# Hybrid decoder trunk: filler products beneath stick-breaking issued as whole tiles of eight

### What does this kernel compute?

```python
for l in range(DEPTH):                       # DEPTH = 2
    h = rmsnorm(x, norm_g[l])
    proj = einsum('bsd,de->bse', h, w_in[l])  # q,k,v,z of every branch, and the gate logits
    ...
    # stick-breaking attention, per block of queries and of keys
    z = einsum('bhqd,bhkd->bhqk', q, k) * scale
    log_stay = where(causal, log_sigmoid(-z), 0)
    after = cumsum(log_stay, reverse=True) - log_stay
    w = where(causal, exp(log_sigmoid(z) + after), 0)
    o_sb = (w @ v) * silu(sb_z)
    ...
    gates = sigmoid(gate_logits + b_gate[l])
    merged = gates[0]*(o_sb@w_br_sb) + gates[1]*(o_dn@w_br_dn) + gates[2]*(o_rt@w_br_ret) + gates[3]*(o_mem@w_br_mem)
    x = x + merged @ w_out[l]
return rmsnorm(x, final_norm_g)
```

### What was edited?

A tile of eight products over the depth becomes one piece, where it was two pieces of four; a v tile becomes one piece, where it was two. The duration that the planner assumes for a piece doubles accordingly. The pieces of y tiles, the instructions, their number and their operands stay the same.

```diff
             for what, w, tc, it in jobs:
                 yield ("pe", [], 1, None, 0.3)
                 p = product()
-                halves = (range(0, 4), range(4, 8))
+                halves = (range(0, 8), )
                 if what == "y":
                     halves = (range(0, w["rows"]), )
                 if what == "v":
-                    halves = (range(0, 2), range(2, 4))
+                    halves = (range(0, 4), )
                 for ks in halves:
                     if ks is not halves[0]:
                         yield ("pe", [], 0, None, 0.3)
                     u = P.unit("f_mm", what=what, l=l, w=w, tc=tc, p=p, ks=ks, first=ks is halves[0], last=ks is halves[-1], it=it)
-                    P.est("pe", 1.8 if what == "v" else 0.27 * len(ks), [p["free"]], p["mm"])
+                    P.est("pe", 3.6 if what == "v" else 0.27 * len(ks), [p["free"]], p["mm"])
```

### What did one profiled run look like?

How to read it: one execution, slowest core, us unless ns; L and a number is a source line. 1 busy time by engine, 2 the same in 40 slices (tenths; PEclk the granted TensorE clock), 3 DMA queues, 4 the chain that set the end, 5 groups by cost and what they waited for, 6 DMA issues and landing times.

```text
span 3934.5 us, 58080 instructions; the slowest of 8 cores (3923.7 to 3934.5 us)
## 1 busy us (share of the span) xinstructions
PE 2844.4 (72%) x18696; PEld 1308.8 (33%) x18696; DVE 2259.0 (57%) x3482; ACT 1893.3 (48%) x2533; POOL 766.9 (19%) x842
## 2 busy tenths in 40 slices
PE   3777755888888857658767777568888887756854
PEld 1344431333333323323223444223333333323321
DVE  3977645566666564434377866456666655533422
ACT  3555322689988411232155542238988962032211
POOL 1644220101123200001045522100102331100100
PEclk9977555899999977669887765679999998866876
DMA  5622010101010211003453300111101011100233
GB/s 149 161 71 71 7 44 0 49 28 38 20 37 26 65 42 27 19 17 88 151 167 103 87 18 1 43 32 30 38 23 41 22 44 55 46 1 19 61 98 107
DMA packets 347018, 211.11 MB, mean 54 GB/s; under 512 B 10096, under 2 KB 325744, under 8 KB 346736
## 3 DMA queue, kind: packets, MB, share of 16 engines
q1 hardware_dynamic: 346736, 207.39, 18.5%
HBM read 190.59 MB, written 16.78 MB: 53 GB/s over the span
## 4 chain that ended last, share of the span: by engine, by line
PE 41%; DVE 18%; issue 18%; ACT 14%; DMA 4%; POOL 3%; DVEq 0%; POOLq 0%; SPq 0%; ACTq 0%; PEldq 0%
PE zz L2343 6%; PE ps L2458 4%; DVE s_dacc L1759 3%; PE zz L2364 3%; DVE s_rden L1895 3%; DVE s_eg L2022 3%; PE zz L2356 3%; ACT s_ez L1660 2%; PE zz L2097 2%; PE zz L2105 2%; PE zz L2426 2%; ACT s_spb L1662 2%; PE zz L2430 1%; DMA s_xt<-xT 1%; PE zz L2348 1%
## 5 line engine op out<-in xcount | busy, mean ns | idle before, releaser
L1379 POOL CAST s_wb<-s_wst 128x1024 bf16<-128x1024 f32 (+3 forms) x326 | 334.6, 1040 | 1787.4 <-DVEq L1286 577.5
L2458 PE MATMUL ps<-s_hT,s_wb 128*128 128x512 bf16 x1792 | 464.4, 390 | 9.3 <-DVEq L1286 9.3
L2022 DVE TENSOR_TENSOR s_eg<-s_ez,s_eg 128x1024 bf16<-128x1024 f32 (+2 forms) x288 | 346.2, 1211 | 58.0 <-ACT s_eg L1669 50.5
L1662 ACT ACTIVATE s_spb<-s_ez,s_oneb 128x1024 bf16<-128x1024 f32 (+2 forms) x320 | 326.4, 1020 | 10.5
L1759 DVE SCALAR_TENSOR_TENSOR s_dacc<-s_dxin,s_dncw,s_dacc 128x512 f32<-128x512 f32 x288 | 305.5, 1073 | 33.4 <-ACT s_dacc L1519 26.5
L1660 ACT ACTIVATE s_ez<-zz 128x1024 f32<-128x1024 f32 (+2 forms) x320 | 283.6, 886 | 69.8 <-PE zz L2418 69.1
L1669 ACT ACTIVATE s_eg<-zz 128x1024 bf16<-128x1024 f32 (+2 forms) x288 | 271.1, 946 | 82.2 <-PE zz L2430 79.1
L2343 PE MATMUL zz<-s_hT,s_wb 128*128 128x512 bf16 x1024 | 248.0, 386 | 22.3 <-POOLq L1286 15.3
L2458 PEld LDWEIGHTS ps<-s_hT,s_wb 128*128 128x128 bf16 x1792 | 158.8, 99 | 221.0 <-issue 80.9
L2134 PE MATMUL zz<-s_hT,s_wb 128*128 128x512 bf16 x784 | 197.9, 402 | 36.6 <-POOL s_wb L1379 31.5
L2016 DVE TENSOR_TENSOR s_Ts<-s_Ts,s_spb 128x1024 bf16<-128x1024 bf16 (+3 forms) x256 | 166.9, 652 | 91.0 <-ACT s_spb L1662 84.6
(11 more groups left out here) (327 smaller groups left out, 5365.1 us busy)
## 6 DMA issues: line engine op xcount, KB each, us to landing
s_wst<-w_in SPq DMA_DIRECT2D x252, 512.0 KB, 4.0
s_xt<-xT SPq DMA_DIRECT2D x8, 2048.0 KB, 12.3
s_wst<-w_out SPq DMA_DIRECT2D x16, 512.0 KB, 4.9
x_mid<-s_xt SPq DMA_DIRECT2D x4, 2048.0 KB, 7.8
s_xt<-x_mid SPq DMA_DIRECT2D x4, 2048.0 KB, 12.6
outT<-s_xt SPq DMA_DIRECT2D x4, 2048.0 KB, 7.8
s_wst<-w_mem_kv SPq DMA_DIRECT2D x8, 512.0 KB, 4.1
s_wst<-w_br_dn SPq DMA_DIRECT2D x16, 256.0 KB, 2.6
```

The lines of the kernel that those rows point to most:

```text
L1379: pool.tensor_copy(out=wbp[w["slot"] % 4][:, 0:r, 0:n], in_=wst[i % 3][:, 0:r, 0:n]).then_inc(SE("w_cast"), 1)
L1662: act.activation(out=spb[i][:, :, cs], in_=ez[u["n"] % 3][:, :, cs], func=AF.Ln, bias=oneb[:, 0:1], scale=1.0)._wait_ge(*S_(u["ez"])).then ...
L2022: dve.tensor_tensor(out=w, in0=ez[u["n"] % 3][:, :, cs], in1=w, op=ALU.mult)._wait_ge(*S_(u["eg"])).then_inc(SE("sb_wv"), 1)
L2458: i = pe.matmul(b[:, :], lhsT=wb(w)[:, k, :], rhs=src[:, k, tsl(u)], start=(k == 0), stop=(k == n - 1))
```

### How long did it take before?

| what | value |
|---|---|
| timed runs, us | 3939.08, 4089.22, 4131.7 |
| profiled execution: its time / its span, us | 3936.0 / 3934.5 |
| spans of the cores in it, us | 3923.7 to 3934.5 |
| TensorE (PE) busy | 2844.4 us, 72% |
| VectorE (DVE) busy | 2259.0 us, 57% |
| ScalarE (ACT) busy | 1893.3 us, 48% |
| GpSimd (POOL) busy | 766.9 us, 19% |
| filler products of q, k, z, gates and merges (L2458) | first starts at 705.2 us, last at 3217.8 us |

### What happened to the run time?

The edit cost 1.2% of the run time.

The kernel takes 1.0119 times as long as before, 95% interval 1.0073 to 1.0165: slower, by about 47 us. The profiled execution takes 3991.8 us, where it was 3936.0 us. Timed executions: 3991.81, 3995.43, 4101.89 and 4121.97 us after; 3939.08, 3953.71, 4089.22 and 4131.7 us before. In the longer ones of both kernels the cores of one half of the chip ran at a lower clock; the ratio leaves these out, the medians (4048.66 and 4021.47 us) don't.

What follows compares the result with a forecast made beforehand. ScalarE's exp, ln, exp chain was taken to bound the stick-breaking stages, TensorE close behind; 0.4 x 0.5 x 266 = 53 us of pushes on the profiled 3936 us led to 3985 us expected, 8 times in 10 between 3935 and 4050.

Steps and rivals of the forecast that it cites:

- ScalarE's chain sets the pace, with TensorE close behind: Stick-breaking stages: ScalarE's exp, ln and exp, busy 430.0 of 480 us, set the pace; TensorE is busy 422.6 us.
- the 530 us given for them: The forecast's length for each of the two stick-breaking stages, the only places where the change was to act.
- A whole tile pushes what stands behind it by 1.04 us, and four in ten of such pushes, at half their size, cost time: 53 us: Both layers' 256 split tiles: pushes from every second half make 266 us; 0.4 x 0.5 of that costs 53 us.
- Its factors 0.4 and 0.5: Four in ten pushes hit a step where ScalarE waits; about half the push falls into a gap TensorE had anyway.
- It is G that comes late: Stick-breaking steps: with the whole tile in front, G starts about 1.04 us later; ScalarE's waits for G were 30.7 us.
- one step of the timeline: Ln pass ended at 911.10 us, G started at 911.44 behind four filler products; ScalarE then idled 1.40 us.
- Everything else stays where it is; with a clock of 0.98 to 0.99 there is nothing to gain: Stick-breaking stages: same products and operands, granted clock already 0.98 to 0.99; shorter bank holds and fewer interruptions give little.
- On the other side: whole tiles let filler pack into ScalarE's long passes, 3886 us: TensorE at 88% limits; packing removes most of 30.7 us waits per layer, 3936 - 50. Faster by over 2%: 0.04.
- 3985 us, from 3936 us: Whole kernel: expected time against the profiled execution's 3936 us; within 2%: 0.68, slower by over 2%: 0.28.

### Why the time came out as it did, and where the prediction held and failed

The cause of the 1.2%: TensorE runs its instructions in order, and a filler tile (eight projection, gate or merge products beneath attention) issued as one piece keeps it for 1.90 us, where a piece of four took 1.04 us. The attention products of the stick-breaking steps stand behind it, and ScalarE, whose three passes over each step set the pace, stands idle for them. One run shows this. With every other engine's order left as in the kernel before, and the second half of each of the 256 split tiles moved up behind the first on TensorE alone, the kernel took 1.0140 times as long (1.0103 to 1.0176), ScalarE's idle time before its two exps grew by 62 us and the two stages by 61 us, at an unchanged mean clock (0.813, was 0.814). That one step costs as much as the whole change; what the planner then does differently with whole tiles moves the loss from 1.4% to 1.2%, a difference within the intervals. That the 1.2% in the change's own order is the same loss is inferred from this, from its longer waits for the product that sums over keys (G; 0.93 us each in one stage, 0.58 before), and from a run in which whole tiles were held back to the old pace and the kernel took 1.0206 times as long.

The Trainium skill, page "PSUM — Partial Sum Buffer", section "Engine vs sequencer instructions", says that the queues of ScalarE, VectorE and GpSimd are strictly first in, first out, and that matmuls start and complete in program order. The traces agree: a G product whose input was ready at 786.14 us started at 787.22 us, behind eight filler products that had begun at 785.48 us.

Point by point:

- *ScalarE's chain sets the pace, with TensorE close behind.* It held. ScalarE's busy time moved by 7 us over the whole kernel (1893.3 to 1900.6), and its idle time in each stick-breaking stage went from about 60 to 84 us. The stages are longer than the 530 us given for them, 605 us from the first filler product to the last.
- *A whole tile pushes what stands behind it by 1.04 us, and four in ten of such pushes, at half their size, cost time: 53 us.* The profiled execution grew by 55.8 us and the ratio is worth about 47 us, so the sum came out near. Its terms did not, and that is in part luck. The push was sized too large: a whole tile takes 1.90 us and a whole v tile 1.96 us, so it is about 0.9 us, and all 256 pushes make about 221 us, not 266. The share was sized too small: with the tiles joined on TensorE alone 62 us were lost, 0.28 of 221 and not 0.2. Its factors 0.4 and 0.5 came from the number of waits in one window and from TensorE's idle time there; neither was measured. And what is late is another product (next point).
- *It is G that comes late.* This step failed. In the first stage, filler in front of a G product whose ln pass was done summed to 54 us before and 51 us after; in front of a score product that could start it went from 33 to 83 us. The forecast read one step of the timeline, in which G was behind filler, and took it for the rule; with tiles in halves the planner had put 206 score products, but only 124 G, between the two halves of a tile. With the tiles joined on TensorE alone both sums grew, the one for score products most (33 to 76 us, and 54 to 70 us for G). Most of ScalarE's added wait is still booked in front of the second exp (79.1 to 105.0 us), and less of it in front of the first, which waits for the score product (15.9 to 27.6 us). A likely reason is that a late first exp no longer covers the time in which G runs; no run shows that apart.
- *Everything else stays where it is; with a clock of 0.98 to 0.99 there is nothing to gain.* This step failed too, as the forecast gave no term to the order and the clock. The planner orders all engines by the same durations, and a tile, once begun, can no longer be interrupted; so filler moved ahead of attention. It ended about 80 us earlier than attention in each stage, and in the last 78 us of the first one the granted clock averaged 0.71 (0.96 before), that is between the levels of 1.2 and 2.4 GHz and more than half of the time at the lower; TensorE was busy 54.07 of those 78 us. From 1180 to 1200 us, again without filler, it was at the lower level throughout (0.50), with TensorE busy 15.5 of the 20 us. The mean clock of the kernel fell from 0.814 to 0.800. The Trainium skill, page "TensorE: Matmul & The Clock Gate", section "What's actually happening", says that a clock gate passes half of the pulses or all of them, by how busy the array has been. The trace agrees, with stretches at half speed that come once filler is gone. This looks like a cause, and isn't the main one: with whole tiles held back to the old pace, filler lasted to the end, the mean clock was 0.808, and the kernel was no faster (1.0206 against 1.0119).
- *On the other side: whole tiles let filler pack into ScalarE's long passes, 3886 us.* Filler did pack more densely (384 instead of 276 products up to the first exp of the second head pair), but ScalarE's waits grew with it.
- *3985 us, from 3936 us.* As a ratio this is 1.0125, and 1.0119 was measured. But the time was set against one execution of 3936 us, the shortest known then, while the median of the three timed runs known was 4089.22 us. Against that median 3985 us reads as faster by 2.5%, which is not what the argument said and not what happened. The step that failed is the choice of the base: three runs from 3939 to 4132 us spread wider than the effect, and a forecast about 1% must be given as a ratio.

What stays open: how much of the 84 us of ScalarE's idle time in a stage comes from the stretches at a low clock. No run held the clock up there. It can't be much of the loss. The last head pair, which holds the 78 us at 0.71, had no more ScalarE idle time than before (17.6 us against 18.2 us). The third pair, in which the earlier stretch without filler began, had 28.9 us against 16.2, but with whole tiles held back, and no such stretch, it had 28.0 us too. Open is also why v tiles in one piece, alone, cost 0.5% (1.0021 to 1.0072) with ScalarE's idle time in a stage hardly changed (63 us against 60).

### What carries over to other kernels?

Background work on an in-order engine is paid by its longest piece that can't be interrupted, measured against the slack of the chain it runs beneath: here pieces of 1.04 us cost nothing that shorter ones won back, and pieces of 1.90 us cost 1.2 to 1.4% of the kernel. Shorter is not better without end: with pieces of two products that each stood back by 0.3 us, filler fell behind and the kernel took 1.8% longer, and with no such lead inside a tile it took the same as with pieces of four. And when one engine's order is changed alone, ask who was ordered for its old finish times. Moving attention products up between the halves of a tile went with 141.1 us of VectorE's waits for tiles instead of 49.2, and a kernel 3.0% slower than the one before, where whole tiles cost 1.2%. The mirror of the same edit, which delayed no tile, gave the clean answer.

### What did the runs show of the hardware that was not expected?

How far the clock falls was not expected. The granted clock drops to a mean of 0.71 in a stretch in which TensorE is still busy 54.07 of 78 us, once the filler beneath attention is gone, and to 0.50 in one in which it is busy 15.5 of 20 us. In the stage before the change, with filler to the end, it was 0.92 to 1.00 in slices of 40 us. Beneath a chain of small products, filler also keeps the clock up. In the last 78 us ScalarE, which set the pace, was busy 67.23 us at a clock of 0.71 and 67.27 us at 0.96, so the lower clock can't have cost much there.
